# Moving the stores of an FFN's hidden rows and operand sums from ScalarE's DMA queue to SyncE's

## The chip, the cores and the metric

The kernel runs on one core of one Trainium2 chip. The core has five engines that the text names: PE (TensorE, matrix products), DVE (VectorE), ACT (ScalarE), POOL (GpSimd) and SP (SyncE, which only waits and issues DMAs). Each runs its own list of instructions in order; semaphores order them against each other. A DMA can be issued by SP or by ACT, and an engine that issues one does it at its place in its list. The metric is the device time of one execution in microseconds (us), smaller is better.

## What is computed

One decoder layer, float32, sequence 1024, model width 1024: retention heads and sparse latent attention side by side, then a SwiGLU FFN of width 2816, then a gated input embedding. The change lies in the FFN:

```python
f = rms_norm(x, pre_ffn_g)
f = (silu(f @ w_ffn_gate) * (f @ w_ffn_up)) @ w_ffn_down     # (1024,1024)x(1024,2816), (1024,2816)x(2816,1024)
x = x + rms_norm(f, post_ffn_g)
e = p @ w_ple_up
gate = sigmoid(x @ w_ple_gate)
x = x + rms_norm(gate * e, ple_norm_g)
```

## The kernel before

Every engine has one hand-written list; the order of the calls in it is the order of the work. Nothing is planned at run time, all is held by semaphores. A float32 product is made of three matmuls of reduced-precision parts (`mm3`, lines 662 to 664): each operand is cast to a high part on ACT (`*_hi`, tiles that end in h), and DVE subtracts to get the low part (`*_lo`, tiles that end in l).

**The gate/up loop.** The 22 column tiles of the hidden width (FT = 22) are passes g = 0 to 21. Passes 0 and 1 are a prologue; `for g in range(G0, FT)` with G0 = 2 runs the other 20 on all of SP, PE, ACT and DVE. A pass computes a gate tile and an up tile with seven half-size products instead of eight (a 2x2 Strassen-Winograd scheme over rows and contraction), in the order `PRODUCTS = (1, 6, 5, 7, 2, 4, 3)`. A product is 4 x 3 matmuls of 512 columns. What a pass needs:

- `gate_up(g)` (SP, L551): two DMAs of 512 KB, the raw weights of pass g, into `RAWS[g % 2]`. In pass g SP issues those of g + 2, once PE has finished product 4 of pass g.
- `weight_sums(g + 1)` (DVE, L1894 to L1899): four sums of the raw weights of the next pass, tile ss; it waits for those weights to have landed. `weights_hi` and `weights_lo` split them (gh, ssh, uh and gl, ssl, ul).
- `row_half(name, g)` (DVE): the combinations of the products. "c12" and "h2" of pass g - 1 finish the second half of its hidden rows; "u2" of pass g (L1923) adds product 6 to s1; PE's product 7 of pass g waits for "u2", because it takes over the bank that "u2" reads. "u3" (L1931) waits for product 7, and product 4 waits for "u3".
- every second pass, sums for the down product: `row_sums(phi)` (DVE, L2021 to L2027; even passes) makes sums of hidden tiles, `down_sums(phi)` (DVE, L2036; odd passes 3 to 19, and passes 20 and 21) makes sums of four w_ffn_down blocks that `load_down_blocks(phi)` (SP, L585) fetched. Both go to DRAM.
- stores to DRAM, issued by ACT: `store_hidden(g)` (L1449, one DMA of 512 KB, after "h2" of g), `store_row_sums(phi)` (L1455, two of 512 KB), `store_down_sums(phi)` (L1460, four of 256 KB).

DVE's list of one pass is: c12(g-1), h2(g-1), u2(g), weight_sums(g+1), weights_lo(g+1, 0), u3, c22, weights_lo 1 and 2, row_sums or down_sums, c21, h1.

**The down loop.** 77 steps n, each 4 x 3 matmuls; `down(n)` (SP, L606 and L612) loads two 256 KB tiles into a ring of six (DRING = 6), `down_hi` and `down_lo` split them. Steps 0 to 10 read hidden tiles and plain weights, later ones also the stored sums. Beside steps 7 to 9 SP loads w_ple_up (1 MB, wur), p (1 MB, ptr) and the first w_ple_gate block.

Of the kernel before, what the change touches and what calls it, by code (L numbers as in the profile page):

```python
# [38 lines left out]
FT = FF // P  # L39
# [39 lines left out]
def build(nc, x, p, positions, pre_mix_g, w_in, ret_norm_g, ret_norm_b, kv_norm_g, idx_k_norm_g,  # L79
# [299 lines left out]
    G0 = 2  # L379
# [28 lines left out]
    def tile_of(g):  # L408

        return g // 2 + FH * (g % 2)  # L410
# [23 lines left out]
    DRING = 6  # L434
# [26 lines left out]
    def _(sp):  # L461
        x_t = x.rearrange("b (r p) d -> p (b r) d", p=P)

        def row_gain(dst, g, sm):
            sp.dma_start(dst[:, :], g[0:1, :].to_broadcast([P, g.shape[1]])).then_inc(s[sm], 16)
# [108 lines left out]
        sp.wait_ge(s["v_gl"], 2)  # L574
        gate_up(3)

        def load_down_blocks(phi):

            before = WT_ORDER.index(phi)
            sp.wait_ge(s["move_wt"], 128 * before)  # L580
            if before == 0:
                sp.wait_ge(s["v_ht"], len(PROLOGUE))
                sp.wait_ge(s["t_gu"], len(PROLOGUE))
            for b, (f, dh) in ((12, (phi, 1)), (11, (phi, 0)), (22, (phi + FH, 1)), (21, (phi + FH, 0))):
                sp.dma_start(WT[b][:, :], w_ffn_down[0, f * P:(f + 1) * P, dh * 512:(dh + 1) * 512])\  # L585
                  .then_inc(s["move_wt"], 16)

        def down(n):

# [21 lines left out]
                src = wt_dram[phi, i]  # L611
            sp.dma_start(RWB[n % DRING][:, :], src).then_inc(load_dr[n % DRING], 16)  # L612

        for g in range(G0, FT):
            if g in WT_AT:
                load_down_blocks(WT_AT[g])
            if g + 2 < FT:
                sp.wait_ge(s["t_gu"], gu_at(g, 4))
                gate_up(g + 2)
            if g == FT - 2:  # L620
                down(0)
        for n in range(1, DRING):
            down(n)

        def load_x1(i):
            r = ROWS_IN_TURN[i]
# [4 lines left out]
        for n in range(DRING, DSTEPS):  # L631
            down(n)
            if n == 7:
                sp.dma_start(WUR[:, :, :], w_ple_up[0].rearrange("(k p) d -> p k d", p=P)).then_inc(load_wg[0], 16)
            if n == 9:
                sp.wait_ge(st_h[1], sums_stored(FH - 2))
                sp.dma_start(PTR[:, :, :], p[0, 0].rearrange("(k q) c -> q k c", q=P)).then_inc(s["load_pn"], 16)
            if n in GATE_STEP:
                k = GATE_STEP.index(n)
                sp.dma_start(WGR[:, k, 1, :], w_ple_gate[0, k * P:(k + 1) * P, :]).then_inc(load_wg[k % 2], 16)  # L640
            if n == 50:
                row_gain(GPF2, post_ffn_g, "load_gain")
                row_gain(GPL, ple_norm_g, "load_gain")
            if n in (60, 62):
                load_x1((n - 60) // 2)
        for i in range(RT):
# [455 lines left out]
    def _(act):  # L1102
# [338 lines left out]
            sc.copy(AH[i][:, :], RWA[i][:, :]).then_inc(s["a_dhh"], 1)  # L1441
            sc.copy(BH[i][:, :], RWB[i][:, :]).then_inc(s["a_dhh"], 1)

        def store_hidden(g):

            phi, j = divmod(g, 2)
            act.wait_ge(s["v_ht"], ev_at[("hidden", g, 1) if g < 2 else ("h2", g)])
            src = HBP[j][:, :, :] if phi == 0 else HB[phi % 2][j]
            act.dma_start(h_dram[tile_of(g)], src).then_inc(st_h[phi % 2], 16)  # L1449

        def store_row_sums(phi):
            act.wait_ge(s["v_hs"], 4 * (phi + 1))
            act.wait_ge(st_h[phi % 2], hidden_stored(phi))
            for j in range(2):
                act.dma_start(hs_dram[phi, j], HB[phi % 2][j]).then_inc(st_h[phi % 2], 16)  # L1455

        def store_down_sums(phi):
            act.wait_ge(s["v_wt"], 4 * (WT_ORDER.index(phi) + 1))
            for i, b in enumerate((11, 12, 22, 21)):
                act.dma_start(wt_dram[phi, i], WT[b][:, :]).then_inc(s["move_wt"], 16)  # L1460

        for g in range(2):
            store_hidden(g)
        for g in range(G0, FT):
            if g > G0:
                silu_second(g - 1)
            first_term(g)
            if g == G0:
                store_row_sums(0)
            else:  # L1470
                store_hidden(g - 1)
            if g + 1 < FT:
                for part in range(3):
                    weights_hi(g + 1, part)
            else:
                for n in range(4):
                    down_hi(n)
            silu_first(g)
            if g in ROW_SUMS_AT:
                store_row_sums(ROW_SUMS_AT[g])  # L1480
            if g in WT_AT:
                store_down_sums(WT_AT[g])
        silu_second(FT - 1)

        def square_into(use, src, col):
# [31 lines left out]

        for n in range(4, DSTEPS):
            down_hi(n)
            if n == 5:  # L1520
                store_hidden(FT - 1)
            if n == 12:
                store_row_sums(FH - 1)
            if n == 10:
                act.wait_ge(load_wg[0], 16)
                sc.copy(WUH[:, :, :], WUR[:, :, :]).then_inc(s["a_wgh"], 1)
            if n in (14, 15):
                act.wait_ge(s["load_pn"], 16)
                act.wait_ge(s["move_wt"], wt_stored(FH - 2))
                sc.copy(PTH[:, n - 14, :], PTR[:, n - 14, :]).then_inc(s["a_pth"], 1)  # L1530
            for m in (1, 2):
                if 0 <= n - last_step(m) - DRING < 4:
                    read_product(m, n - last_step(m) - DRING)
            if 0 <= n - last_step(2) - DRING - 4 < 4:
                square_half(0, n - last_step(2) - DRING - 4)
            if 0 <= n - last_step(5) - DRING - 4 < 4:
                square_half(1, n - last_step(5) - DRING)
            if n in range(last_step(4) + DRING + 1, last_step(4) + DRING + 5):
                square_half(0, n - last_step(4) - DRING - 1 + 4)
            if n - 3 in GATE_STEP:  # L1540
                k = GATE_STEP.index(n - 3)
                act.wait_ge(load_wg[k % 2], 16 * (k // 2 + 2 - k % 2))
                sc.copy(WG[:, k, 0, :], WGR[:, k, 1, :]).then_inc(s["a_wgh"], 1)
# [18 lines left out]
    def _(dve):  # L1562
# [484 lines left out]
        for g in range(G0, FT):  # L2047
            if g > G0:
                row_half("c12", g - 1)
            if g > G0:  # L2050
                row_half("h2", g - 1)
            row_half("u2", g)
            if g + 1 < FT:
                weight_sums(g + 1)
                weights_lo(g + 1, 0)
            else:
                for n in range(2):
                    down_lo(n)
            row_half("u3", g)
            row_half("c22", g)  # L2060
            if g + 1 < FT:
                weights_lo(g + 1, 1)
                weights_lo(g + 1, 2)
            else:
                for n in range(2, 4):
                    down_lo(n)
            if g in ROW_SUMS_AT:
                row_sums(ROW_SUMS_AT[g])
            if g in WT_AT:
                down_sums(WT_AT[g])  # L2070
            row_half("c21", g)
            row_half("h1", g)
# [47 lines left out]

        for n in range(4, DSTEPS):
            down_lo(n)
            if n == 8:
                row_sums(FH - 1)
            if n == 10:
                dve.wait_ge(s["a_wgh"], 1)
                v.tensor_tensor(WUL[:, :, :], WUR[:, :, :], WUH[:, :, :].bitcast(F32), ALU.subtract)\
                 .then_inc(s["v_wgl"], 1)
            if n in (14, 15):
                dve.wait_ge(s["a_pth"], n - 14 + 1)  # L2130
                v.tensor_tensor(PTL[:, n - 14, :], PTR[:, n - 14, :], PTH[:, n - 14, :].bitcast(F32), ALU.subtract)\
                 .then_inc(s["v_ptl"], 1)
            for m in (6, 7, 5):
                if 0 <= n - last_step(m) - DRING < 4:
                    read_sum(m, n - last_step(m) - DRING)
            if n in (last_step(4) + DRING, last_step(4) + DRING + 1):
                for r in range(2):
                    read_sum(4, 2 * (n - last_step(4) - DRING) + r)
            if n - 3 in GATE_STEP:
                k = GATE_STEP.index(n - 3)  # L2140
                dve.wait_ge(s["a_wgh"], k + 2)
                v.tensor_tensor(WG[:, k, 1, :], WGR[:, k, 1, :], WG[:, k, 0, :].bitcast(F32), ALU.subtract)\
                 .then_inc(s["v_wgl"], 1)
            if n in (last_step(4) + DRING + 2, last_step(4) + DRING + 3):
                out_variance(n - last_step(4) - DRING - 2)
            if n in (last_step(4) + DRING + 3, last_step(4) + DRING + 4):
                make_x2(n - last_step(4) - DRING - 3)
# [202 lines left out]
```

## Time and profile before

| | us |
|---|---|
| time, median of 3 runs | 1551.62 (1551.48 to 1555.07) |
| the profiled execution's own time | 1551.62 |
| its span, first to last instruction | 1549.8 |
| PE busy | 1462.8 |
| DVE busy | 1090.0 |
| ACT busy | 590.9 |
| mean granted TensorE clock | 0.991 |

The profiled execution is the median run; 1.8 us of its time lie outside the span. The profile has a page (busy times, slices, queues, the chain of work that ended last, the costliest groups) and answers to questions: waits (who waited for whom), timelines (instructions in order of time) and windows (busy time and clock of a stretch). In a timeline row the first number is the start in us from the span's start, the second the duration; "x4" is four merged instructions; in brackets stands the engine's idle time before and what ended it. SPq and ACTq are the sequencers that issue DMAs.

### The profile page before, as it was taken

To read this page: it belongs to the slowest core of one execution; us is meant where nothing else is said; L and a number is where in the kernel's file an instruction comes from. 1 tells how busy PE (TensorE), PEld (TensorE's weight loads), DVE (VectorE), ACT (ScalarE), POOL (GpSimd) and SP (SyncE) were. 2 spreads that over 40 slices of the span, in tenths; PEclk is the share of its full clock that TensorE was granted. 3 is DMA by queue.
4 is the path that set the end of the run, shared out by engine and by line. 5 is a ranking of instruction groups with operands and counts; after the bars stand their busy time and mean duration, and the time that the engine had idled before them with its cause. 6 is when DMAs were issued, how large, how long until landed. Compare 5 with 4: busy or idle time off the path is not lost.

```text
span 1549.8 us, 19529 instructions
## 1 busy us (share of the span) xinstructions
PE 1462.8 (94%) x7060; PEld 1165.0 (75%) x7060; DVE 1090.0 (70%) x1615; ACT 590.9 (38%) x1130; POOL 245.6 (16%) x368
## 2 busy tenths in 40 slices
PE   5999999998779989999999999999999999999997
PEld 5887788886655566666678888888888788888886
DVE  4648969896678889994367777777777576657443
ACT  5344443215443444434443222222222365544211
POOL 5444456607700000000000000000000000000000
PEclk9999999999999999999999999999999999999999
DMA  6212223217110000001033454454445876763111
GB/s 198 74 52 77 67 87 110 98 67 289 48 55 28 28 28 28 14 15 55 15 95 111 138 175 169 164 180 166 163 163 199 289 260 235 237 218 122 56 55 41
DMA packets 134541, 180.82 MB, mean 117 GB/s; under 512 B 11824, under 2 KB 75056, under 8 KB 134448
## 3 DMA queue, kind: packets, MB, share of 16 engines
q1 hardware_dynamic: 118960, 144.99, 29.1%
q10 hardware_dynamic: 15488, 34.61, 5.8%
q8 instruction: 56, 0.92, 0.2%
q14 instruction: 37, 0.30, 0.1%
HBM read 126.09 MB, written 53.48 MB: 116 GB/s over the span
## 4 chain that ended last, share of the span: by engine, by line
PE 69%; DVE 11%; DVEq 6%; issue 5%; ACT 3%; POOL 3%; DMA 2%; SPq 1%; ACTq 0%; POOLq 0%
PE ps L662 19%; PE ps L664 19%; PE ps L663 19%; PE ps L888 5%; DVEq L1689 4%; DVE m L1686 3%; DVE lm L1778 2%; DVE sc L1675 2%; DVEq L1687 2%; PE ps L833 1%; DMA rb<-in_w_ffn_down 1%; PE ps L850 1%; PE ps L841 1%; ACT pt L1260 1%; PE ps L779 1%
## 5 line engine op out<-in xcount | busy, mean ns | idle before, releaser
L1686 DVE MAX8 m<-sc 128x8 f32<-128x384 f32 (+5 forms) x192 | 171.1, 891 | 13.1 <-issue 2.9
L1688 DVE MATCH_REPLACE8 sc<-m,sc 128x384 f32<-128x384 f32 (+5 forms) x192 | 168.2, 876 | 0.3 <-issue 0.3
L2193 POOL TENSOR_TENSOR smf<-smf,sml 128x1 f32<-128x1 f32 x16 | 9.1, 579 | 744.6 <-DVE smf L2100 630.2
L662 PE MATMUL ps<-wbh,xth 128*128 128x512 f32 (+1 forms) x320 | 119.9, 375 | 2.5 <-DVE xtl L1582 2.5
L662 PE MATMUL ps<-bh,ah 128*128 128x512 f32 x308 | 120.1, 390 | 0.1
L664 PE MATMUL ps<-bh,al 128*128 128x512 f32 x308 | 119.9, 389 | 0.0
L663 PE MATMUL ps<-bl,ah 128*128 128x512 f32 x308 | 119.8, 389 | 0.0
L663 PE MATMUL ps<-wbl,xth 128*128 128x512 f32 (+1 forms) x320 | 119.0, 372 | 0.0
L664 PE MATMUL ps<-wbh,xtl 128*128 128x512 f32 (+1 forms) x320 | 118.9, 372 | 0.0
L2044 DVE TENSOR_TENSOR al<-ra,ah 128x512 fp32r<-128x512 f32 x77 | 53.1, 690 | 79.4 <-ACT ah L1441 79.3
L1251 ACT ACTIVATE lm<-lm,sml 128x128 f32<-128x128 f32 (+7 forms) x64 | 49.6, 774 | 127.2 <-DVE sml L1778 126.6
L662 PE MATMUL ps<-th,ssh 128*128 128x512 f32 x240 | 93.4, 389 | 0.0
L663 PE MATMUL ps<-tl,ssh 128*128 128x512 f32 x240 | 93.4, 389 | 0.0
L664 PE MATMUL ps<-th,ssl 128*128 128x512 f32 x240 | 93.4, 389 | 0.0
L2193 POOL TENSOR_TENSOR sml<-sml 128x1 f32<-128x1 f32 (+1 forms) x29 | 34.6, 1193 | 368.5 <-DVE sml L1796 340.5
L1441 ACT CAST ah<-ra 128x512 fp32r<-128x512 f32 x77 | 47.8, 621 | 100.1 <-DMA rb<-in_w_ffn_down 50.2
L2199 POOL TENSOR_TENSOR wbl<-raw,wbh 128x512 fp32r<-128x512 f32 (+1 forms) x56 | 68.3, 1224 | 98.7 <-ACT wbh L1122 98.6
L850 PE MATMUL ps<-pt,ckv 128*128 128x128 f32 x576 | 75.5, 277 | 0.1
L850 PEld LDWEIGHTS ps<-pt,ckv 128*128 128x128 f32 x576 | 70.5, 193 | 4.3 <-issue 4.1
L833 PE MATMUL ps<-ckvt,ql 128*128 128x512 f32 (+3 forms) x192 | 72.8, 489 | 0.8 <-ACT ql L1241 0.7
L662 PEld LDWEIGHTS ps<-wbh,xth 128*128 128x128 f32 x320 | 62.0, 194 | 11.7 <-issue 2.7
L664 PEld LDWEIGHTS ps<-wbh,xtl 128*128 128x128 f32 x320 | 62.0, 194 | 10.2
(284 smaller groups left out, 3604.3 us busy)
## 6 DMA issues: line engine op xcount, KB each, us to landing
raw<-in_w_in SPq DMA_DIRECT2D x48, 256.0 KB, 3.1
wt<-in_w_ffn_down SPq DMA_DIRECT2D x44, 256.0 KB, 7.3
down_sums<-wt ACTq DMA_DIRECT2D x44, 256.0 KB, 5.1
ra<-hidden_sums SPq DMA_DIRECT2D x44, 256.0 KB, 3.0
rb<-down_sums SPq DMA_DIRECT2D x44, 256.0 KB, 3.8
raws<-in_w_ffn_gate SPq DMA_DIRECT2D x21, 512.0 KB, 4.0
raws<-in_w_ffn_up SPq DMA_DIRECT2D x21, 512.0 KB, 5.3
ret_rows<-stg SPq DMA_DIRECT2D x32, 320.0 KB, 3.5
```

The lines of the kernel that those rows point to most:

```text
L662: pe.matmul(o, ah, wh, start=start, stop=False, skip_group_check=resumes)
L663: pe.matmul(o, ah, wl, start=False, stop=False, skip_group_check=resumes)
L664: return pe.matmul(o, al, wh, start=False, stop=stop, skip_group_check=resumes)
L833: m = pe.matmul(pair(t % 2)[:, k0:k1], QL[b % 2][:, h, :], CKVT[:, k0:k1], start=True, stop=True)
L850: m = pe.matmul(bank(6)[:, (h % 4) * P:(h % 4 + 1) * P], CKV[:, j, :], PT[t % 2][:, j * P:(j + 1) * P], start=(j == 0), stop=(j == b))
L888: m = pe.matmul(pair(2)[:, dh * 512:(dh + 1) * 512], src, WO[:, k, dh * 512:(dh + 1) * 512], start=(k == 0), stop=(k == KT - 1))
L1251: sc.activation(LM[t % 2][:, 0:keys], LM[t % 2][:, 0:keys], ACT.Exp, scale=-1.0, bias=cols["nmax"][:, t % 4:t % 4 + 1], accum_out=cols["su ...
L1686: v.max(M8[:, :], sc_b)
L1688: v.match_replace(sc_b, M8[:, :], sc_b, PICKED)
L1689: dve.drain()
L2044: v.tensor_tensor(lo[i][:, :], raw[i][:, :], hi[i][:, :].bitcast(F32), ALU.subtract)\
L2199: g_.tensor_tensor(WBL[c % 2][:, k, 0:w], RAW[raw_slot(n)][:, 0:w], WBH[c % 2][:, k, 0:w].bitcast(F32), ALU.subtract).then_inc(s["p_wlo"], 1)
```

## The change

The three functions that store move from ACT's list to SP's. On SP, pass g of the gate/up loop now issues, in this order: store_hidden(g-1); store_row_sums(0) in pass 2; load_down_blocks; store_row_sums; store_down_sums (odd passes to 19); gate_up(g+2). The last pass's stores, row_sums(10) and the two gain vectors (1 x 1024 rows spread over 128 partitions, 512 KB each) now go between the loads of down steps 3, 4, 5 and 6. On DVE, weight_sums(g+1) moves ahead of "h2" and "u2", and row_sums(10) from after down step 8 to after step 5.

```diff
@@ SP @@
+        for g in range(2):
+            store_hidden(g)
         for g in range(G0, FT):
+            if g > G0:
+                store_hidden(g - 1)
+            if g == G0:
+                store_row_sums(0)
             if g in WT_AT:
                 load_down_blocks(WT_AT[g])
+            if g in ROW_SUMS_AT:
+                store_row_sums(ROW_SUMS_AT[g])
+            if g in WT_AT and g + 2 < FT:
+                store_down_sums(WT_AT[g])
             if g + 2 < FT:
                 sp.wait_ge(s["t_gu"], gu_at(g, 4))
                 gate_up(g + 2)
             if g == FT - 2:
+                store_down_sums(WT_AT[g])
                 down(0)
-        for n in range(1, DRING):
+        for n in range(1, 4):
             down(n)
+        store_down_sums(WT_AT[FT - 1])
+        store_hidden(FT - 1)
+        for n in range(4, DRING):
+            down(n)
+        store_row_sums(FH - 1)
+        row_gain(GPF2, post_ffn_g, "load_gain")
+        row_gain(GPL, ple_norm_g, "load_gain")
+        sp.wait_ge(s["move_wt"], wt_stored(FH - 2))
...
-            if n == 50:
-                row_gain(GPF2, post_ffn_g, "load_gain")
-                row_gain(GPL, ple_norm_g, "load_gain")
@@ ACT: the same three functions and their calls go @@
-            if g == G0:
-                store_row_sums(0)
-            else:
-                store_hidden(g - 1)
...
-            if g in ROW_SUMS_AT:
-                store_row_sums(ROW_SUMS_AT[g])
-            if g in WT_AT:
-                store_down_sums(WT_AT[g])
...
-            if n == 5:
-                store_hidden(FT - 1)
-            if n == 12:
-                store_row_sums(FH - 1)
@@ DVE @@
                 row_half("c12", g - 1)
+            if g + 1 < FT:
+                weight_sums(g + 1)
             if g > G0:
                 row_half("h2", g - 1)
             row_half("u2", g)
             if g + 1 < FT:
-                weight_sums(g + 1)
                 weights_lo(g + 1, 0)
...
-            if n == 8:
+            if n == 5:
                 row_sums(FH - 1)
```

The waits inside the three store functions are the old ones: store_hidden(g) waits for "h2" of g, store_row_sums for row_sums and the landed hidden tiles, store_down_sums for down_sums.

## Rows read from the trace of the kernel before

**Rows 1.** Waits of PE, 780 to 1560 us: total us, times, longest.
```profile
PE ps L662 <- DVE u3b L1931: 3.6, 1, 3.6
```

**Rows 2.** Windows: stretch, us, busy us of PE, PEld, DVE, ACT, POOL, clock, DMA share, GB/s.
```profile
353.40:356.70 3.30, 3.30 (x17) 2.85 (x16) 3.05 (x6) 1.19 (x4) 2.34 (x7) 0.50 0.87 313
...
426.40:429.40 3.00, 2.68 (x22) 2.49 (x22) 2.93 (x3) 1.44 (x3) 0.00 (x0) 1.00 0.00 0
...
828.00:1189.00 361.00, 361.00 (x1595) 298.91 (x1594) 263.67 (x342) 99.97 (x114) 0.00 (x0) 1.00 0.48 164
...
1206.70:1210.00 3.30, 2.81 (x7) 2.26 (x8) 3.27 (x6) 1.90 (x4) 0.00 (x0) 0.50 0.00 0
```

**Rows 3.** Timeline of PE: products 7 and 2 of pass 20, pass 21, down step 6.
```profile
1178.98 0.39 PE L662 MATMUL ps<-th,ssh 128*128 128x512 f32 x1
...
1181.70 0.39 PE L662 MATMUL ps<-fth,gh 128*128 128x512 f32 x1
...
1203.23 0.39 PE L664 MATMUL ps<-fth,gl 128*128 128x512 f32 x1
1207.19 0.77 PE L662 MATMUL ps<-th,uh 128*128 128x512 f32 x1 [3.56 <-DVE u3b L1931]
...
1230.38 0.39 PE L662 MATMUL ps<-bh,ah 128*128 128x512 f32 x1
```

**Rows 4.** Timeline of SP's queue: gate_up(21), load_down_blocks(10), second loads of down(1) and down(5).
```profile
1168.29 0.38 SPq L551 DMA_DIRECT2D raws<-in_w_ffn_gate  x1
1168.72 0.94 SPq L551 DMA_DIRECT2D raws<-in_w_ffn_up  x1
1177.86 1.76 SPq L585 DMA_DIRECT2D wt<-in_w_ffn_down  x4
...
1198.69 0.43 SPq L612 DMA_DIRECT2D rb<-in_w_ffn_down  x1
...
1216.26 0.48 SPq L612 DMA_DIRECT2D rb<-in_w_ffn_down  x1
```

**Rows 5.** Timeline of DVE, passes 19 to 21 and down step 5.
```profile
1166.99 2.86 DVE L2036 TENSOR_TENSOR wt<-wt,wt 128x512 f32<-128x512 f32 x4
...
1176.46 0.69 DVE L1923 TENSOR_TENSOR u2b<-ps,s1b 128x512 f32<-128x512 f32 x1 [3.22 <-PE ps L664]
1177.07 0.68 DVE L1894 TENSOR_TENSOR ss<-raws 128x512 f32<-128x512 f32 x1
...
1178.99 0.69 DVE L1899 TENSOR_TENSOR ss<-raws,ss 128x512 f32<-128x512 f32 x1
...
1188.21 0.69 DVE L2027 TENSOR_TENSOR hb<-hb,hb 128x512 f32<-128x512 f32 x1
...
1206.36 0.68 DVE L1931 TENSOR_TENSOR u3b<-ps,s1b 128x512 f32<-128x512 f32 x1
...
1215.65 0.69 DVE L1951 TENSOR_TENSOR hbx<-hbx,u2b 128x512 f32<-128x512 f32 x1 [0.70 <-ACT u2b L1366]
...
1222.80 0.69 DVE L2044 TENSOR_TENSOR bl<-rb,bh 128x512 fp32r<-128x512 f32 x1
```

**Rows 6.** Timeline of ACT's queue: store_down_sums of pass 19, store_row_sums of pass 20.
```profile
1169.89 1.94 ACTq L1460 DMA_DIRECT2D down_sums<-wt  x4
...
1188.93 0.81 ACTq L1455 DMA_DIRECT2D hidden_sums<-hb  x2
```

**Rows 7.** The page's DMA issues: count, KB, median us to landing.
```profile
raws<-in_w_ffn_up SPq DMA_DIRECT2D x21, 512.0 KB, 5.3
```

**Rows 8.** Landing of both raws loads, all 42 issues of L551.
```profile
DMA to landing us min/median/max: 3.8/5.0/9.0
```

**Rows 9.** Waits of ACT, passes 2 to 20 (828 to 1189 us).
```profile
ACT gh L1328 <- DMA raws<-in_w_ffn_up: 11.1, 5, 3.4
```

**Rows 10.** Timeline of PE in the retention stage: two idle times.
```profile
352.50 0.49 PE L777 MATMUL ps<-rst,qkt 128*128 128x128 f32 x2 [1.96 <-POOL st L2274]
...
426.38 0.49 PE L777 MATMUL ps<-rst,qkt 128*128 128x128 f32 x2 [2.04 <-POOL st L2274]
```

More of the change, by code:

```diff
@@ L575, in _, with store_hidden, store_row_sums @@
         gate_up(3)
+        def store_hidden(g):
+            phi, j = divmod(g, 2)
+            sp.wait_ge(s["v_ht"], ev_at[("hidden", g, 1) if g < 2 else ("h2", g)])
+            src = HBP[j][:, :, :] if phi == 0 else HB[phi % 2][j]
+            sp.dma_start(h_dram[tile_of(g)], src).then_inc(st_h[phi % 2], 16)
+        def store_row_sums(phi):
+            sp.wait_ge(s["v_hs"], 4 * (phi + 1))
+            sp.wait_ge(st_h[phi % 2], hidden_stored(phi))
+            for j in range(2):
+                sp.dma_start(hs_dram[phi, j], HB[phi % 2][j]).then_inc(st_h[phi % 2], 16)
         def load_down_blocks(phi):
@@ L586, in load_down_blocks, with store_down_sums @@
                   .then_inc(s["move_wt"], 16)
+        def store_down_sums(phi):
+            sp.wait_ge(s["v_wt"], 4 * (WT_ORDER.index(phi) + 1))
+            for i, b in enumerate((11, 12, 22, 21)):
+                sp.dma_start(wt_dram[phi, i], WT[b][:, :]).then_inc(s["move_wt"], 16)
         def down(n):
@@ L1442, in down_hi @@
             sc.copy(BH[i][:, :], RWB[i][:, :]).then_inc(s["a_dhh"], 1)
[L1444 to L1463, printed above, removed]
         for g in range(G0, FT):
```

## The prediction, on record before the changed kernel was run

> **What bounds the kernel now.** I read the waits of PE first, then the windows, then the timelines around the change. The waits show what can be won: in the FFN and behind it PE has a single wait of over 2 us, 3.6 us for "u3" of DVE [rows 1]. The windows show a stage without slack for PE and with slack for all others: from 828 to 1189 us, passes 2 to 20 of the gate/up loop, PE is busy for 361 of 361 us at the full clock, DVE for 264, ACT for 100 [rows 2]. The timeline of PE gives the beat: the first matmuls of product 7 and of product 2 behind it stand 1181.70 - 1178.98 = 2.72 us apart [rows 3], so a pass of seven products takes 19.04 us. In this stage only what keeps PE waiting costs time, and ACT's list, from which the stores are taken, keeps nobody waiting. The one bubble is 3.56 us ahead of product 4 of pass 21 [rows 3]: "u3" stands on DVE behind down_lo(1), which needs the load that SP issued at 1198.69 only [rows 4]. Behind it the clock is granted at 0.50 for a stretch [rows 2]: 7 matmuls in 3.0 us (1207.19 to 1210.2) instead of 1.6. So all that could be won here is 3.6 + 1.4 = 5.0 us, 0.3% of the time, about what a measurement of this kernel can tell from no change (0.3%, 4.7 us).
>
> **The loads of the weights, before.** SP issues gate_up(g+2) in pass g when product 4 is done: in pass 19 at 1168.29, the up half at 1168.72 [rows 4]. The first place in pass 20 at which PE could be hurt by them after the change is product 7, at 1178.98 [rows 3], 10.7 us later. Before, product 7 doesn't depend on them: "u2" is done at 1177.15, ahead of weight_sums [rows 5].
>
> **Part 1: the stores ahead of gate_up, with weight_sums ahead of "u2".** Neither costs much by itself; the two together make a loop. Follow an odd pass, with pass 19's times:
>
> - SP now stands at store_down_sums until down_sums is done. DVE ends them at 1166.99 + 2.86 = 1169.85 [rows 5]. That is 1.6 us after gate_up was issued before.
> - four stores take the issuer 1.94 us [rows 6]: 1169.89 + 1.94 = 1171.83.
> - gate_up: the up half starts 0.43 us after the gate half [rows 4]: 1172.26.
> - it lands 5.3 us later, the median [rows 7]: 1177.56.
> - weight_sums, now ahead of "h2" and "u2": from 1177.07 to 1178.99 + 0.69 = 1179.68 [rows 5], 2.61 us: 1180.17, with the start a little behind the landing 1180.20.
> - "h2" and "u2", 0.69 us each, 1.34 together, since an instruction starts up to 0.1 ahead of its forerunner's end where it doesn't depend on it: 1181.54.
> - PE starts 0.15 us after DVE's end (1206.36 + 0.68 = 1207.04, PE at 1207.19) [rows 3, 5]: 1181.69 instead of 1178.98. **A stall of 2.7 us.**
>
> In an even pass row_sums is as late: in pass 20 it ends at 1188.21 + 0.69 = 1188.90 [rows 5], 18.08 us after the pass began (1178.98 less three products is 1170.82), as down_sums in pass 19 (1169.85 - 1151.78 = 18.07). Two stores issue in 0.81 us instead of 1.94 [rows 6], so the stall is 1.6 us. It doesn't fade: "u3" waits for product 7, and the weight splits, the sums and with them the next gate_up follow "u3", so each pass starts from the shifted product 7 and loses the same again. The first late gate_up is that of pass 3, the last that of pass 19: 9 odd and 8 even passes, 17 stalls.
>
> The landing is the disputed cost. It is 3.8 us at least and 9.0 at most [rows 8]. At 3.8 the stalls are 1.2 and 0.1 us, at 9.0 they are 6.4 and 5.3. Between: before, ACT waited for landed weights in 5 of 18 passes, 3.4 us at the longest [rows 9], so some come about 3 us late, 5 x 3 / 18 = 0.8 us on the mean. And now 1 MB of stores stands directly ahead of the load: the stores of pass 19 (issued from 1169.89) had landed at 1177.86, when SP, which waited for them, went on [rows 4, 6], so 2 MB, with the weights from 1168.29 [rows 4], took 9.6 us. In the sum above 2 MB have 7.7 us (1169.89 to 1177.56); if they need 9.6, the odd stalls grow by 1.9 us. Between nothing and 1.9 I take the 0.8 us of the late landings on top of the median: **3.5 us in odd passes, 2.4 in even ones: 9 x 3.5 + 8 x 2.4 = 50.7 us.** Bounds: 9 x 1.2 + 8 x 0.1 = 12 and 9 x 6.4 + 8 x 5.3 = 100.
>
> load_down_blocks now waits behind store_hidden(g-1), about 0.9 us ahead of product 7; its four loads then have 7 us until down_sums. I cost this at nothing; if they need over 7 us, the odd passes get that excess too.
>
> **Part 2: the clock.** After the idle 3.56 us the clock was at half, after 1.96 us too (353.4), after 2.04 us it stayed full (426.4) [rows 2, 3, 10]. So stalls of 3.5 us should bring the half level each time, those of 2.4 every second time: 9 + 4 = 13 times about 1.5 us (1.4 in the one case above, 1.7 if the whole stretch is filled with matmuls) = **19.5 us**. Bounds: none, and 17 x 1.7 = 29. The Trainium skill, "TensorE: Matmul & The Clock Gate", section "HAM oscillation — how this bites in real kernels", tells of a loop that waits for a DMA in each iteration and restarts at half clock every time; by it all 17 stalls would pay, 6 us more than I take.
>
> **Part 3: the last pass and the down loop.** The bubble at 1203 us stays: down(1) is still behind load_down_blocks(9), which waits for the landed stores of the sums that DVE ends in pass 20. Its price before is in the measured time: nothing to add, up to 2 us if the single queue lands them later.
>
> What is new: down(6) stands behind store_row_sums(10), which waits for row_sums(10), behind down_lo(5) on DVE. The chain: "h2" of 21 ends 1215.65 + 0.69 = 1216.34 [rows 5]; with 0.4 to 0.5 us for each issue, as in [rows 4, 6], the store takes 0.5, down(4) 0.9, and down(5)'s second load at about 1218.2 (1216.26 before [rows 4]). From that issue to the end of down_lo(5) it took 1222.80 + 0.69 - 1216.26 = 7.2 us [rows 4, 5]: 1225.4. Four sums of 0.72: 1228.3. Stores 0.8, gains 0.8, first load of down(6) 0.4: its second load is issued at 1230.3; 7.2 us more and the 0.15: PE could start step 6 at 1237.7 and needed it at 1230.38 [rows 3]. Stall 7.3 us, with 2 MB of stores and gains just ahead of it in the queue up to 5 more; I take 9.5. The ring of six has run empty and must be refilled beside wur and ptr: 1 us. The clock once: 1.5. **12 us**, bounds 7 and 17. The late gain load of step 50 that goes away was hidden (PE had no wait there).
>
> ACT issues nothing any more: worth nothing, since it held up nothing.
>
> **Sum.** 50.7 + 19.5 + 12 = 82 us. The profiled execution took 1551.62 us (span 1549.8, 1.8 outside), which is also the median run: 1551.6 + 82 = **1634 us**, 5.3% slower.
>
> **The rivals.**
>
> - *Light*: the loads land in near 3.8 us, because before they had the traffic of the other queue beside them. The even stalls then nearly vanish and the clock seldom falls: 12 to 37 us of stalls, 0 to 13 for the clock, 7 to 10 for the tail, 1571 to 1600. For it: 13 of 18 landings were on time beside such traffic. Chance 0.13.
> - *Heavy*: stores and weights in one queue need 8 us or more, or the down blocks are late too: 9 x 5.4 + 8 x 4.3 = 83 us, clock 25, tail 15: 1675, and up to 1700. For it: the 9.6 us for 2 MB. Against: such lateness was seen in few passes. Chance 0.11.
> - *No change*: the transfers are hidden anyway. The Trainium skill, "DMA: Bandwidth & Descriptors", section "Issuing engines are not separate DMA queues", says that DMAs issued by several engines run on the same 16 DMA engines and that issuing from several only saves the issuer's time, usually small; if that were all, moving the stores would change nothing. As a mechanism here: product 7 stays on time if the up half lands within 5.3 - 2.7 = 2.6 us of its issue in odd passes; the fastest of 42 took 3.8. And step 6 would have to find its load 7 us earlier. 1552. Chance 0.03.
> - *Faster*: with the stores out of ACT's list and in order with the loads, down(1) comes 3.6 us earlier and the one bubble closes, without the stalls: 1546.6. It decides only if SP reaches down(1) at 1195 instead of 1198; it waits for stores of sums that DVE ends 2.8 us behind 1188.90 [rows 5], at 1191.7, and has four loads to issue (1.76 us [rows 4]) in between. Chance 0.03.
> - The forecast, 1600 to 1670: 0.70.
>
> **Range.** 1587 to 1685: it leaves out the no-change and faster cases (0.06), the lower part of the light one and the top of the heavy one. Faster 0.03, same 0.03, slower 0.94.
>
> **What the profile after would show.** In some 17 passes PE waits for "u2" ahead of product 7, 1.6 to 4 us, longer behind odd passes than behind even ones. DVE's order in a pass is c12, the four sums, h2, u2, and what ends its idle time ahead of the sums is the landing of the up weights. SP issues gate_up about 20 us into an odd pass and 19 into an even one, instead of 16.5. Half-clock stretches stand behind most of the stalls, the mean granted clock is near 0.96. One PE wait of 7 us or more stands at down step 6. I am wrong if gate_up isn't issued late, or if the weights land within 4.0 us of a pass's beginning all the same: product 7 begins at 3 x 2.72 = 8.16, and landing to product 7 takes 2.61 + 0.03 + 1.34 + 0.15 = 4.1 us.

## The result, and the profile after

| | before | after |
|---|---|---|
| median, us | 1553.01 (4 runs) | 1654.88 (4 runs, 1651.18 to 1657.09) |
| ratio to before | 1 | 1.0653, 95% interval 1.0628 to 1.0678 |
| profiled execution, us (span) | 1551.62 (1549.8) | 1656.54 (1654.7) |
| mean granted clock | 0.991 | 0.968 |

The kernel is 6.5% slower. The forecast was 1634 us, range 1587 to 1685. Measured by the profiled executions the change cost 104.9 us where the sum said 82.

The waits of PE from 780 to 1560 us, after:

```profile
PE ps L696 <- DVE u2b L1925: 55.2, 17, 3.9
PE ps L696 <- DVE bl L2046: 11.3, 2, 10.1
PE ps L696 <- DVE u3b L1933: 4.3, 1, 4.3
```

The first row is new: 17 waits for "u2" ahead of product 7, one in each pass from 4 to 20. The second is new too: 10.1 us at down step 6 and 1.2 us later on. The third is the old bubble of [rows 1], 0.7 us longer. Two of the 17 on the timeline of PE, and the first matmuls of passes 3 and 21:

```profile
847.60 0.39 PE L696 MATMUL ps<-fth,gh 128*128 128x512 f32 x1
...
1141.23 0.39 PE L698 MATMUL ps<-th,ssl 128*128 128x512 f32 x1
1145.13 0.71 PE L696 MATMUL ps<-th,ssh 128*128 128x512 f32 x1 [3.52 <-DVE u2b L1925]
1145.65 0.63 PE L697 MATMUL ps<-tl,ssh 128*128 128x512 f32 x1
...
1169.18 0.79 PE L696 MATMUL ps<-th,ssh 128*128 128x512 f32 x1 [3.10 <-DVE u2b L1925]
...
1279.38 0.39 PE L696 MATMUL ps<-fth,gh 128*128 128x512 f32 x1
```

Passes 3 to 20 took 1279.38 - 847.60 = 431.8 us; before they took 18 x 19.04 = 342.7. That is 89.1 us, of which 55.2 are the waits. In the rest, 33.9 us, PE works, but most of that time slowly. The windows show it (stretch, us, busy PE, PEld, DVE, ACT, POOL, clock, DMA share, GB/s); the mean clock over the loop was 1.00 before [rows 2]:

```profile
847.60:1279.40 431.80, 376.64 (x1514) 303.64 (x1513) 248.16 (x324) 95.12 (x108) 0.00 (x0) 0.92 0.43 131
1146.00:1148.50 2.50, 2.50 (x7) 1.94 (x6) 0.21 (x1) 0.10 (x1) 0.00 (x0) 0.50 1.00 293
1046.30:1053.00 6.70, 5.96 (x14) 4.70 (x15) 2.25 (x3) 1.71 (x2) 0.00 (x0) 0.50 0.69 235
1305.20:1331.80 26.60, 16.54 (x74) 13.37 (x73) 8.02 (x13) 4.78 (x9) 0.00 (x0) 0.89 0.68 225
1326.20:1336.30 10.10, 4.52 (x11) 3.56 (x12) 3.25 (x6) 3.42 (x6) 0.00 (x0) 0.50 1.02 382
```

The mean of 0.92 is rounded. A mean of 0.915 to 0.925 over 431.8 us, when the only levels seen are full and half, is 65 to 73 us at half, and half of that, 32 to 37 us, is lost. The stretches at half in the loop, added up from the trace, are 65 us: one behind each of the 17 waits, and in passes 11 (the third row) and 19 it lasted twice as long. PE worked for 61.5 of them, so that is 31 us of the 33.9. The 3 us that are left are put down to PE's restarts, which kernel 5 below shows at the full clock.

SP's queue, to lay beside [rows 4, 6]: first the end of an even pass (14, until 1133.30) and the gate_up that it issues behind its stores, then the same for an odd pass (15, until 1157.76):

```profile
1132.32 1.18 SPq L588 DMA_DIRECT2D hidden_sums<-hbx  x2
1133.54 0.86 SPq L551 DMA_DIRECT2D raws<-in_w_ffn_gate  x1
1134.44 1.42 SPq L551 DMA_DIRECT2D raws<-in_w_ffn_up  x1
1144.28 0.34 SPq L582 DMA_DIRECT2D hidden_rows<-hb  x1
1144.66 2.28 SPq L598 DMA_DIRECT2D wt<-in_w_ffn_down  x4
1156.82 1.79 SPq L604 DMA_DIRECT2D down_sums<-wt  x4
1158.65 0.57 SPq L551 DMA_DIRECT2D raws<-in_w_ffn_gate  x1
1159.26 0.89 SPq L551 DMA_DIRECT2D raws<-in_w_ffn_up  x1
```

gate_up stands behind the stores, and the stores behind DVE's sums (DVE ended those of pass 14 at 1132.29). DVE, in turn, stands ahead of "u2" for the weights:

```profile
1131.60 0.69 DVE L2029 TENSOR_TENSOR hbx<-hbx 128x512 f32<-128x512 f32 x1
...
1141.03 0.69 DVE L1896 TENSOR_TENSOR ss<-raws 128x512 f32<-128x512 f32 x1 [6.80 <-DMA raws<-in_w_ffn_up]
...
1142.96 0.69 DVE L1901 TENSOR_TENSOR ss<-raws,ss 128x512 f32<-128x512 f32 x1
1143.57 0.69 DVE L1953 TENSOR_TENSOR hb<-hb,u2b 128x512 f32<-128x512 f32 x1
1144.39 0.69 DVE L1925 TENSOR_TENSOR u2b<-ps,s1b 128x512 f32<-128x512 f32 x1
```

Read it as one ring, in which each step waits for the one before: DVE's sums of pass 14 end at 1132.29; SP issues their stores, and behind them the up half at 1134.44; it lands at 1141.0; DVE makes the four weight sums, "h2" and "u2", which ends at 1145.08; PE starts product 7 at 1145.13; and "u3" and all that leads to the next sums stand behind product 7.

The page's row of the up half, and the landing of all 42 loads of the weights; before, in [rows 7, 8], these were 5.3 and 3.8/5.0/9.0. After:

```profile
raws<-in_w_ffn_up SPq DMA_DIRECT2D x21, 512.0 KB, 5.9
...
DMA to landing us min/median/max: 4.0/5.8/6.9
```

The end of the FFN: h2 of pass 21 on DVE, the last row sums, SP's queue, and step 6 on PE.

```profile
1306.83 0.69 DVE L1953 TENSOR_TENSOR hbx<-hbx,u2b 128x512 f32<-128x512 f32 x1 [0.70 <-ACT u2b L1400]
...
1318.77 0.69 DVE L2029 TENSOR_TENSOR hbx<-hbx 128x512 f32<-128x512 f32 x1
```
```profile
1319.49 1.18 SPq L588 DMA_DIRECT2D hidden_sums<-hbx  x2
1320.71 0.86 SPq L465 DMA_DIRECT2D gpf<-in_post_ffn_g  x1
1321.62 1.18 SPq L465 DMA_DIRECT2D gpl<-in_ple_norm_g  x1
1322.90 0.40 SPq L624 DMA_DIRECT2D ra<-hidden_rows  x1
1323.34 0.49 SPq L630 DMA_DIRECT2D rb<-in_w_ffn_down  x1
```
```profile
1305.24 0.39 PE L696 MATMUL ps<-bh,ah 128*128 128x512 f32 x1
...
1331.78 0.79 PE L696 MATMUL ps<-bh,ah 128*128 128x512 f32 x1 [10.06 <-DVE bl L2046]
```

The row sums end at 1319.46; SP issues their two stores and the two gain vectors, and the second load of down(6) only at 1323.34; step 6 starts 8.4 us after that.

### The profile page after: what moved, and what is told of

The parts are those of the page before. It is cut to its first block, busy times and chain, and to the rows that moved or that the text cites. A ratio compares the mean times of both kernels' runs of the same rounds, so it can differ in the third digit from the quotient of the medians.

```text
span 1654.7 us, 19529 instructions
## 1 busy us (share of the span) xinstructions
PE 1500.3 (91%) x7060; PEld 1187.6 (72%) x7060; DVE 1088.6 (66%) x1615; ACT 591.1 (36%) x1130; POOL 245.6 (15%) x368
## 3 DMA queue, kind: packets, MB, share of 16 engines
q1 hardware_dynamic: 134448, 179.60, 33.9%
## 4 chain that ended last, share of the span: by engine, by line
PE 49%; DVE 21%; DMA 8%; issue 7%; DVEq 6%; SPq 3%; ACT 3%; POOL 3%; POOLq 0%; ACTq 0%
PE ps L696 13%; PE ps L698 12%; PE ps L697 12%; DMA raws<-in_w_ffn_up 6%; PE ps L922 4%; DVEq L1691 4%; DVE m L1688 3%; DVE ssl L1910 2%; DVE wt L2038 2%; DVE lm L1780 2%; DVE sc L1677 1%; DVEq L1689 1%; DMA rb<-in_w_ffn_down 1%; PE ps L867 1%; SPq L604 1%
## 5 line engine op out<-in xcount | busy, mean ns | idle before, releaser
L696 PE MATMUL ps<-th,ssh 128*128 128x512 f32 x240 | 107.7, 449 | 55.2 <-DVE u2b L1925 55.2
L696 PE MATMUL ps<-bh,ah 128*128 128x512 f32 x308 | 121.5, 394 | 11.3 <-DVE bl L2046 11.3
L696 PEld LDWEIGHTS ps<-th,ssh 128*128 128x128 f32 x240 | 51.3, 214 | 73.6 <-DVE u2b L1925 62.8
L697 PE MATMUL ps<-tl,ssh 128*128 128x512 f32 x240 | 103.9, 433 | 0.0
L698 PE MATMUL ps<-th,ssl 128*128 128x512 f32 x240 | 103.8, 433 | 0.0
L1896 DVE TENSOR_TENSOR ss<-raws 128x512 f32<-128x512 f32 x20 | 13.8, 692 | 112.8 <-DMA raws<-in_w_ffn_up 112.8
L696 PEld LDWEIGHTS ps<-bh,ah 128*128 128x128 f32 x308 | 58.4, 190 | 24.1 <-DVE bl L2046 12.2
```

Source lines behind the costliest of these rows:

```text
L696: pe.matmul(o, ah, wh, start=start, stop=False, skip_group_check=resumes)
L697: pe.matmul(o, ah, wl, start=False, stop=False, skip_group_check=resumes)
L698: return pe.matmul(o, al, wh, start=False, stop=stop, skip_group_check=resumes)
```

## The experiments

Ratios are to runs of the kernel before on the same chip. "u2 waits" are PE's waits ahead of product 7: us in total, times.

| kernel | median us | ratio (95%) | u2 waits |
|---|---|---|---|
| changed kernel | 1654.88 | 1.0653 (1.0628 to 1.0678) | 55.2, 17 |
| 1 sums behind u2 | 1573.96 | 1.0118 (1.0102 to 1.0135) | none |
| 2 before, sums first | 1566.15 | 1.0064 (1.0047 to 1.0081) | 6.4, 4 |
| 3 gate_up ahead | 1570.40 | 1.0097 (1.0080 to 1.0114) | 0.2, 1 |
| 4 SP waits, ACT stores | 1641.11 | 1.0548 (1.0525 to 1.0571) | 45.6, 17 |
| 5 wait, gate_up, stores | 1583.61 | 1.0182 (1.0167 to 1.0196) | 9.9, 17 |
| 6 filled stalls | 1632.53 | 1.0493 (1.0476 to 1.0509) | 13.4, 17 |
| 7 old tail | 1641.22 | 1.0552 (1.0537 to 1.0567) | 55.4, 17 |
| 8 before, u3 first | 1553.51 | 0.9991 (0.9981 to 1.0001) | none |
| 9 all on SP, mended | 1552.02 | 0.9981 (0.9971 to 0.9991) | none |
| 10 before, loads early | 1548.22 | 0.9954 (0.9938 to 0.9969) | none |

### 1 to 3: is it the late weights, DVE's order, or both?

Kernel 1, the changed one with DVE's old order:

```diff
-            if g + 1 < FT:
-                weight_sums(g + 1)
             if g > G0:
                 row_half("h2", g - 1)
             row_half("u2", g)
             if g + 1 < FT:
+                weight_sums(g + 1)
```

> The changed kernel with weight_sums(g+1) back behind h2 and u2 on DVE; the stores stay on SP, gate_up is as late as in the changed kernel. My theory (late weights hurt only because u2 stands behind the sums that wait for them): PE's 17 waits ahead of product 7 go, passes take near 19.1 us again, the 15 us of the last pass and the down loop stay: 1565 to 1580 us. Rival (the late weights, or stores and weights in one queue, cost the time by themselves): the passes stay near 24 us and the time near 1655.

Measured 1.0118: of 6.5% there are 5.4 gone, and no wait for "u2" is left. Late weights alone cost little: passes 3 to 20 took 346.3 us against 342.7. Its waits of PE:

```profile
PE ps L696 <- DVE bl L2046: 11.8, 2, 10.5
PE ps L696 <- DVE u3b L1933: 7.0, 4, 5.8
```

The weights still land late, now up to 9.6 us into a pass, and the sums behind "u2" push "u3" to the edge: passes took 19.0 to 19.9 us, and the bubble of pass 21 grew to 5.8 us.

Kernel 2, the kernel before with only this order turned round:

```diff
+            if g + 1 < FT:
+                weight_sums(g + 1)
             if g > G0:
                 row_half("h2", g - 1)
             row_half("u2", g)
             if g + 1 < FT:
-                weight_sums(g + 1)
```

> The kernel before with weight_sums(g+1) moved ahead of h2 and u2, all else old: ACT issues the stores, gate_up is on time. My theory: weights that land over 4.0 us into a pass hurt, and 5 of 18 did so before, by about 2 us each, in part with the clock: 1560 to 1572 us. Rival (DVE's order alone makes the loop slow, whenever the weights come): above 1630.

Measured 1.0064, four waits of 6.4 us together, in passes 5, 8, 11 and 20, whose weights landed over 5 us into them. DVE's order alone costs a tenth of the change. Behind the two longer waits (2.1 and 2.3 us, passes 5 and 11) the clock fell to half; behind the shorter ones (1.2 and 0.9 us) it stayed at full. Passes 5 and 8:

```profile
897.10:900.30 3.20, 3.20 (x9) 2.46 (x8) 1.23 (x1) 2.74 (x3) 0.00 (x0) 0.50 0.42 159
...
956.90:966.00 9.10, 9.06 (x40) 7.51 (x41) 7.13 (x8) 3.58 (x4) 0.00 (x0) 1.00 0.15 59
```

Kernel 3, the changed one with gate_up at its old time:

```diff
+            if g + 2 < FT:
+                sp.wait_ge(s["t_gu"], gu_at(g, 4))
+                gate_up(g + 2)
             if g in ROW_SUMS_AT:
                 store_row_sums(ROW_SUMS_AT[g])
             if g in WT_AT and g + 2 < FT:
                 store_down_sums(WT_AT[g])
-            if g + 2 < FT:
-                sp.wait_ge(s["t_gu"], gu_at(g, 4))
-                gate_up(g + 2)
```

> The changed kernel with gate_up(g+2) issued ahead of the two kinds of stores that wait for DVE in the same pass; all stores stay on SP, the sums stay ahead of u2. My theory (SP's wait for the sums makes gate_up late): the weights are issued about 16.5 us into a pass again, most of the 17 waits go, a few late landings remain, and the last pass and the down loop cost their 15 us: 1572 to 1592 us. Rival (one queue for stores and weights is what slows the landing): the time stays above 1620.

Measured 1.0097, a little better than expected: one wait of 0.2 us. What stays is the bubble of pass 21 and step 6. With all stores on SP's queue the up half landed at most 4.4 us into a pass here; with ACT's stores beside it (kernel 2) up to 6.5. So each half of the change costs little in passes 3 to 20 (late weights alone 3.6 us in kernel 1, DVE's order alone 10.7 in kernel 2 and 1.3 in kernel 3) and the two together cost 89 us: the stall is in the ring, not in a part.

### 4 and 5: the wait, the issue, or the transfers?

Kernel 4: in the loop ACT issues the stores of the sums again, as in the kernel before; SP only waits for them in the same places.

```diff
-            if g in ROW_SUMS_AT:
+            if g in ROW_SUMS_AT and g + 2 < FT:
+                sp.wait_ge(s["v_hs"], 4 * (ROW_SUMS_AT[g] + 1))
+            if g in ROW_SUMS_AT and g + 2 >= FT:
                 store_row_sums(ROW_SUMS_AT[g])
             if g in WT_AT and g + 2 < FT:
-                store_down_sums(WT_AT[g])
+                sp.wait_ge(s["v_wt"], 4 * (WT_ORDER.index(WT_AT[g]) + 1))
```

> The changed kernel, but in the loop ACT issues the stores of the row sums and down sums again; SP only waits in the same places for the same sums ahead of gate_up. It parts the wait from the issue and the queue. My theory: wait (1.6 us), issue (0.8 to 2.3 us) and slower landing add up, so a part of the stall stays: by the trace of before the up half is issued about 18.6 us into a pass, the stall is 0.8 to 1.6 us in each of 17 passes, the clock falls in some of them, time 1585 to 1615 us. Rival A (the wait for the sums is all): near 1650. Rival B (issue and shared queue are all): near 1570.

It came out at 1.0548 (1641 us), outside the 1585 to 1615 that I expected of my theory. The first reading would be rival A, the wait is nearly all. But the gate and the up load were issued at once behind the wait, in the same moment as ACT's stores, and then took longer to land:

```profile
1122.23 1.20 ACTq L1484 DMA_DIRECT2D hidden_sums<-hbx  x2
```
```profile
1122.23 0.37 SPq L551 DMA_DIRECT2D raws<-in_w_ffn_gate  x1
1122.64 0.58 SPq L551 DMA_DIRECT2D raws<-in_w_ffn_up  x1
```
```profile
raws<-in_w_ffn_up SPq DMA_DIRECT2D x21, 512.0 KB, 6.9
```

Kernel 5 parts the two: the same wait, then gate_up, then the stores, all on SP.

```diff
+            if g in ROW_SUMS_AT:
+                sp.wait_ge(s["v_hs"], 4 * (ROW_SUMS_AT[g] + 1))
+            if g in WT_AT and g + 2 < FT:
+                sp.wait_ge(s["v_wt"], 4 * (WT_ORDER.index(WT_AT[g]) + 1))
             if g + 2 < FT:
                 sp.wait_ge(s["t_gu"], gu_at(g, 4))
                 gate_up(g + 2)
+            if g in ROW_SUMS_AT:
+                store_row_sums(ROW_SUMS_AT[g])
+            if g in WT_AT and g + 2 < FT:
+                store_down_sums(WT_AT[g])
```

> The changed kernel; in each pass SP first waits for the sums, then issues gate_up, and only then the stores, all on SP. Beside the run in which ACT issued the stores (1641 us, the up half landed 6.3 to 7.7 us after its issue, beside the stores) it asks whether the wait of 1.6 us or the transfers beside the load made that. Theory A (the wait sets gate_up 1.6 us later and that alone gives 0.7 us of stall, 0.8 + 5.3 + 4.1 less what is at hand; the rest was the company of the stores): 1580 to 1595 us. Theory B (the wait is the cause, whatever moves beside it): above 1630.

Theory A it is: 1.0182, and a wait of 0.58 us a pass where the working said 0.7. The landing is back at 5.3:

```profile
PE ps L700 <- DVE u2b L1929: 9.9, 17, 0.8
...
raws<-in_w_ffn_up SPq DMA_DIRECT2D x21, 512.0 KB, 5.3
```

So of the 3.25 us of wait a pass, 0.6 come from SP's wait for DVE's sums by itself. The rest comes from 1 MB of stores. Means over the 17 loads, from issue and landing of the up half:

| kernel | issued, us from the next pass's start | us to landing | wait of PE, us |
|---|---|---|---|
| 5 wait, gate_up, stores | -0.5 | 5.3 | 0.58 |
| changed kernel, stores ahead | 1.2 | 6.2 | 3.24 |
| 4 stores beside, from ACT | -0.6 | 7.4 | 2.68 |

In the changed kernel the load is issued 1.7 us later than in kernel 5 and lands 0.95 us slower: together 2.65 us, the difference of the waits (2.66). In kernel 4 it is issued as early as in kernel 5 and lands 2.2 us slower, and the wait is 2.1 us longer.

Two things on the side. The passes of kernel 5 took 19.92 us, 0.88 more than before, for a wait of 0.58: 0.3 us are PE's restart (it starts a little behind "u2" and runs its first matmuls slower). And no wait of kernel 5, 0.5 to 0.8 us each, brought the half clock.

### 6: the clock

Twelve more matmuls, whose result nobody reads, fill 2.7 us of the idle time in passes 4 to 20.

```diff
+        def fill(g):
+            ah, al, bh, bl = product_operands(g, 5)
+            for k in range(4):
+                mm3(bank(6), ah[:, k, :], al[:, k, :], bh[:, k, :], bl[:, k, :], k == 0, k == 3)
...
             for m in PRODUCTS:
+                if m == 7 and 4 <= g <= FT - 2:
+                    fill(g)
                 product(g, m)
```

> The changed kernel with 12 more matmuls (2.7 us) into a free bank ahead of product 7 in passes 4 to 20; nobody reads their result. They lie where PE idled 3.3 us. Theory (of a pass's 5.0 us, 3.3 are the late u2 and 1.6 the half clock behind the idle time): the late u2 stays, the clock stays full, passes near 22.5 us, time 1621 to 1631 us. Rival (the clock adds nothing, the 5.0 us are late data): 1650 or more.

Adding 204 matmuls made the kernel faster than the changed one, 1.0493 against 1.0653, some 25 us. "u2" comes no earlier than in the changed kernel (2.7 us of filling and 13.4 / 17 = 0.8 of wait, against 3.25), but the half level is gone from the loop. Passes 3 to 20 of this kernel:

```profile
849.20:1256.90 407.70, 394.26 (x1717) 320.78 (x1716) 247.50 (x324) 95.29 (x108) 0.00 (x0) 1.00 0.45 139
```

So the clock is a cost of its own. Passes 3 to 20 took 407.7 us, 24.1 less than in the changed kernel. Over the 342.7 of before that is 65.0 us: 17 x 2.72 = 46.2 of filling, 13.4 of waits, and 5.4 left, 0.3 a pass, as in kernel 5. The changed kernel has 33.9 left. Of these, then, about 28 us are the clock by this comparison, and 31 by its stretches at half: near a third of the loop's 89.1.

### 7: the end of the FFN

```diff
         for n in range(4, DRING):
             down(n)
-        store_row_sums(FH - 1)
-        row_gain(GPF2, post_ffn_g, "load_gain")
-        row_gain(GPL, ple_norm_g, "load_gain")
-        sp.wait_ge(s["move_wt"], wt_stored(FH - 2))
...
         for n in range(DRING, DSTEPS):
             down(n)
+            if n == 12:
+                store_row_sums(FH - 1)
+            if n == 50:
+                row_gain(GPF2, post_ffn_g, "load_gain")
+                row_gain(GPL, ple_norm_g, "load_gain")
```

> The changed kernel with store_row_sums(10) back behind the loads of down step 12 and the two gain rows back at step 50; DVE makes these sums behind step 5 still. Theory (down(6) waits on SP for sums that stand behind down_lo(5), which empties the ring): the wait of 10 us at step 6 and the half clock behind it go, 1638 to 1645 us. Rival (the load of stores and gains in the queue delays step 6, not the wait): under 4 us gained, 1651 or more.

Measured 1.0552, which is 0.0101 x 1554 = 15.7 us less than the changed kernel, by the medians 13.7. Step 6 has no wait; of the row of 11.3 us this stays, at a later step:

```profile
PE ps L697 <- DVE bl L2047: 0.7, 1, 0.7
```

### 8 to 10: the old bubble, and the stores by themselves

Kernel 8, from the kernel before: in pass 21 "u3" and "c22" go ahead of down_lo(0) and (1).

```diff
-            else:
-                for n in range(2):
-                    down_lo(n)
             row_half("u3", g)
             row_half("c22", g)
...
             else:
-                for n in range(2, 4):
+                for n in range(4):
                     down_lo(n)
```

> The kernel before with one edit: in pass 21 DVE does u3 and c22 ahead of down_lo(0) and down_lo(1). Theory (the one bubble of 3.6 us and its half clock come from u3 behind down_lo(1)): 4 to 5 us less than before, 1546 to 1548 against 1551.6. Rival (the loads that are late there come due at down step 0 anyway, 7 us later): no change.

The rival was nearer: 0.9991 (0.9981 to 1.0001), not told from no change. The bubble went from product 4, and another came, in down step 0, with a stretch at half clock behind it, for "c12" of pass 21, which stands on DVE behind down_lo(1) to (3) and down_sums:

```profile
PE ps L662 <- DVE u2b L1947: 2.8, 1, 2.8
```

Kernel 10, from the kernel before, goes to the loads themselves:

```diff
         for g in range(G0, FT):
+            if g == FT - 1:
+                for n in range(1, 4):
+                    down(n)
             if g in WT_AT:
                 load_down_blocks(WT_AT[g])
...
-        for n in range(1, DRING):
+        for n in range(4, DRING):
             down(n)
```

> The kernel before with one edit on SP: in pass 21 the loads of down steps 1 to 3 go ahead of load_down_blocks(9), which waits for landed stores. Theory (the bubble of pass 21 is these loads behind that wait, and nothing else comes due at that place): PE's wait of 3.6 us and the half clock behind it go and don't come back at down step 1: 4 to 5 us faster, ratio 0.997. Rival (as when u3 went first: the wait only moves to a later instruction): ratio 0.999 to 1.000.

0.9954 (0.9938 to 0.9969): faster than the kernel before by more than the noise, by 5.8 us in the medians, though by 0.46% only. Of 3.6 us of wait 0.7 are left, and the clock stays at full behind them:

```profile
PE ps L665 <- DVE u2b L1950: 0.7, 1, 0.7
```

Kernel 9 keeps every store on SP and takes back the rest: kernels 1, 3 and 7 together, and the loads of steps 1 to 3 ahead of SP's list of pass 21. DVE still makes the last row sums behind step 5.

> All stores stay on SP, as in the changed kernel, but gate_up goes ahead of the stores of the sums, weight_sums goes back behind u2, the last row sums' store and the gains go back behind steps 12 and 50, and the loads of down steps 1 to 3 go ahead of what SP issues in pass 21. Theory (the stores cost nothing on either queue, only their places did): level with the kernel before or up to 5 us faster, 1546 to 1554 on the chip where before takes 1551.6. Rival (stores on SP's queue cost something of their own): 5 us or more above before.

0.9981 (0.9971 to 0.9991): faster than the kernel before by 0.2%, within the 5 us expected. In the loop the stores on SP cost nothing: each pass from 2 to 20 took 19.04 us, as before. Against kernel 10, measured on the same chip, it is 3.8 us slower (1552.02 against 1548.22), and the two intervals don't meet. Its trace has the wait in down step 0 longer, 1.9 us where kernel 10 has 0.7, and a stretch at half clock behind it that kernel 10 doesn't have, together about 3 us:

```profile
PE ps L698 <- DVE u2b L1951: 1.9, 1, 1.9
...
1215.40:1218.70 3.30, 3.30 (x9) 2.55 (x9) 0.69 (x1) 0.11 (x1) 0.00 (x0) 0.50 0.76 274
```

DVE's down_sums of pass 21, which "c12" stands behind, waited for their blocks until 18.3 us into the pass, against 17.1 in kernel 10. SP had issued these loads earlier than in kernel 10 (8.9 us into the pass against 11.1), but right behind the loads of steps 1 to 3 and a 512 KB store, and they landed later. That what stands ahead of them in the queue makes the difference is a reading, not shown; no run parts it.

## Why the prediction was right, and where its sizes were off

The mechanism held, and the time lay within the range. All three terms of the sum came out too low: 55.2 us for 50.7, 33.9 for 19.5, 15.4 for 12. The range held by its width, not by errors that cancel. In turn:

- **What can be won is one bubble of 5 us.** It agrees with the other side: kernel 10 took most of that wait and all of its half clock away and won 5.8 us in the medians.
- **The ring (SP late, weights late, sums ahead of u2, product 7).** Right: 17 stalls in passes 4 to 20, none in kernel 1 and next to none in kernel 3.
- **Its size, 50.7 us.** The waits are 55.2 us. Stalls behind odd passes were 3.1 us on the mean (forecast 3.5), behind even ones 3.4 (forecast 2.4), so the sign "longer behind odd passes than behind even ones" came out the other way. The even ones were mis-sized: I took 0.81 us for two stores and 0.38 and 0.43 to the up half from ACT's and SP's own rows, with the queues apart. Behind two 512 KB stores on one queue SP's issues took 1.18, 0.86 and 1.42 us. The step "1 MB ahead of the load costs between nothing and 1.9 us" was true (1.3 us behind even passes, 0.6 behind odd ones, over the 5.3), but 0.8 us was too little for the even passes. Pass 2, which the sum left out, lost 0.4 us by DVE's order: it took 19.43 us, 19.47 in kernel 2 and 19.04 in kernel 1.
- **The clock, 19.5 us.** This is the largest error: 33.9 us, of which 28 to 31 are the clock; the rest, which the sum left out, is put down to PE's restarts. Every one of the 17 stalls brought the half level, not 13, and in passes 11 and 19 it held for twice as long. The rule of the Trainium skill named in the prediction ("TensorE: Matmul & The Clock Gate", "HAM oscillation — how this bites in real kernels"), that such a loop restarts at half clock every time, agrees with this trace: 17 of 17. I had priced a drop at 1.5 us from the one case with part of its stretch idle; with the stretch filled, and two of them doubled, it is 28 to 31 us / 17 = 1.6 to 1.8. Kernel 6 shows that it is the idle time that brings it.
- **load_down_blocks at nothing.** It held: in the loop DVE waited for nothing ahead of down_sums.
- **The end, 12 us.** 104.9 less 89.1 for passes 3 to 20 and 0.4 ahead of them is 15.4. Step 6 waited 10.1 us (forecast 9.5), and a later step 1.2. Pass 21 took 1305.24 - 1279.38 = 25.9 us against 24.2, so 1.7 more (forecast: nothing, up to 2). The clock was at half for 10.1 us around step 6; PE worked for 4.5 of them, so it cost 2.3 us where 1.5 had been priced.
- **The rivals.** "No change" needed weights that land within 2.6 us; the fastest took 4.0. "Faster" needed the bubble of pass 21 to close; it grew from 3.6 to 4.3 us. "Light" assumed that landings were slowed by the other queue. Kernel 4 shows that this effect is real, but in the changed kernel the stores ahead in the same queue took its place. The top of that rival is also added up wrong: 1551.6 + 37 + 13 + 10 is 1612, not 1600. The DMA rule of the Trainium skill cited there, that issuing from several engines saves only the issuer's time, agrees with the loop of kernel 9: on one queue, in another order, its stores cost nothing. Kernels 4 and 5 show beside it that more can hang on the place of a store, against a load that is needed: on the mean of the 17 passes the load landed 7.4 us after its issue beside the stores of the other queue, and 5.3 ahead of the same stores on its own.

What stays open: why the half level held twice as long in passes 11 and 19, and why three waits of kernel 4 (2.8, 2.8 and 2.0 us, passes 7, 11 and 18) brought no half clock when its other 14, of 2.0 to 3.6 us, did.

## What to carry to other kernels

An engine that issues DMAs in order is a queue like any other: before a store moves to it, ask which load stands behind the store, what the store waits for, and what on the other engines stands behind that load. Two edits that are each nearly free can close a ring that costs on every turn; price the pair, and then look whether the granted clock falls behind each stall of TensorE, which here added more than half of the waits' own time. When a bubble is mended by moving its victim, look at what is due next: here an earlier load made it go, and an earlier consumer only moved it.

## What the runs showed of the hardware

- A 512 KB load landed 5.3 us after its issue when 1 MB of stores followed it on its own queue (kernel 5), and 6.9 us after when the same stores started with it from the other queue (kernel 4), medians of 21.
- The issue of the up half took SP 0.58 us in every pass of kernel 5, 0.89 behind four 256 KB stores on the same queue and 1.42 behind two 512 KB stores (changed kernel). It isn't the stores alone: in the kernel before, without them, it took 0.82 to 1.15 us in six of 18 passes.
- Each of the 17 waits of the changed kernel (2.9 to 3.9 us) was followed by a stretch at half clock, and none of the 17 shorter ones of kernel 5 (0.6 us on the mean) was. Between them it was mixed: in kernel 2 the waits of 2.1 and 2.3 us were followed by one and those of 0.9 and 1.2 us weren't; in kernel 4, 14 of 17 waits of 2.0 to 3.6 us were.
- Filling the idle time of TensorE with 204 matmuls that nobody needs made the changed kernel 1.5% faster (1.0493 against 1.0653); the clock stayed at full.
